# The order in which the second expert layer of a two-block model takes its sixteen experts

## The diff under test

The formula for the place of a rank changes. Ranks 1 to 7 keep the odd places 1, 3, ..., 13. Ranks 8 to 14 now go to the even places 2, 4, ..., 14, so the small half comes largest first. Rank 15 stays at place 15 and expert 0 at place 0.

```diff
-                v.tensor_scalar(alt, rank, -2.0, float(2 * NX - 2), ALU.mult, ALU.add)
+                v.tensor_scalar(alt, rank, float(NX // 2), float(3 - NX), ALU.is_ge, ALU.mult)
                 link(v.tensor_scalar(pos, rank, 2.0, -1.0, ALU.mult, ALU.add))
-                link(v.tensor_tensor(pos, pos, alt, ALU.min))
-                link(v.tensor_scalar(alt, rank, float(NX - 1), float(NX - 1), ALU.is_equal, ALU.mult))
+                link(v.tensor_tensor(pos, pos, alt, ALU.add))
+                link(v.tensor_scalar(alt, rank, float(NX - 1), -1.0, ALU.is_equal, ALU.mult))
                 link(v.tensor_tensor(pos, pos, alt, ALU.add))
```

## The program it belongs to

```python
scores = jax.nn.sigmoid(h @ w_router)                # 16 experts in 4 groups
gsel   = lax.top_k(gscore, 1)[1]                     # one group of 4 for each token
loc    = lax.top_k(cand, TOP_K)[1]                   # 2 experts of that group
wts    = wts / wts.sum(-1, keepdims=True)
out    = (silu(xb @ w1[e]) * (xb @ w3[e])) @ w2[e]   # for the tokens of expert e
y      = sum over a token's two experts of wts * out
```

## Baseline

| what | value |
|---|---|
| median of 3 runs | 2466.89 us (2464.94 to 2468.25) |
| profiled execution, span | 2466.4 us, its own time 2466.4 us |
| instructions | 42712 |
| PE busy | 2322.3 us (94%) |
| DVE busy | 1626.5 us (66%) |
| ACT busy | 946.6 us (38%) |
| POOL busy | 434.0 us (18%) |
| HBM read, written | 595.13 MB, 52.86 MB |

### Profiler output for the unedited kernel

One profiled execution on the slowest core, in us unless ns is written; L12 is line 12 of the kernel. 1 busy time (PEld: TensorE's weight loads), 2 busy tenths in 40 slices (PEclk: granted clock), 3 DMA queues, 4 the chain that ended last, 5 costly groups with the idle time before them and its releaser, 6 DMA issues.

```text
span 2466.4 us, 42712 instructions
## 1 busy us (share of the span) xinstructions
PE 2322.3 (94%) x16387; PEld 1553.6 (63%) x16388; DVE 1626.5 (66%) x2005; ACT 946.6 (38%) x1167; POOL 434.0 (18%) x461
## 2 busy tenths in 40 slices
PE   6999989999999999999969999999999899999985
PEld 2555534557788888888847887666645455555542
DVE  2899985447888888888875661677534633454544
ACT  3000013115777777777754232466421111111111
POOL 0633432220000000000020000211000223233323
PEclk9999989999999999999989999999998899999997
DMA  9111085539999999999992133212543989999997
GB/s 341 57 48 55 34 303 162 175 127 408 422 422 388 392 393 380 386 386 396 344 345 81 68 124 103 87 55 74 192 154 144 386 321 375 406 421 420 420 420 312
DMA packets 154320, 649.12 MB, mean 263 GB/s; under 512 B 27866, under 2 KB 42874, under 8 KB 99458
## 3 DMA queue, kind: packets, MB, share of 16 engines
q1 hardware_dynamic: 126912, 578.45, 59.8%
q0 software_dynamic: 16192, 57.53, 6.4%
q10 hardware_dynamic: 11138, 12.07, 1.4%
HBM read 595.13 MB, written 52.86 MB: 263 GB/s over the span
## 4 chain that ended last, share of the span: by engine, by line
PE 80%; DMA 9%; DVE 4%; issue 3%; ACT 2%; POOL 1%; SPq 1%; DVEq 0%; ACTq 0%; POOLq 0%
PE ps L970 77%; DMA arena<-in_w_dram 4%; DMA arena<-in_w_in_ab_dram 1%; DVE arena L2377 1%; PE ps L1212 1%; DMA xs_d<-arena 1%; ACT arena L1616 1%; PE ps L1190 1%; PE ps L1196 1%; DMA wx<-in_w_dram 1%; DMA arena<-h_d,uix 1%; PE ps L1059 0%; DMA buf_d<-arena 0%; POOL arena L769 0%; SPq L447 0%
## 5 line engine op out<-in xcount | busy, mean ns | idle before, releaser
L970 PE MATMUL ps<-arena 128*32 128x256 f32 (+5 forms) x10296 | 1191.1, 408 | 38.6 <-ACT arena L1616 11.0
L970 PEld LDWEIGHTS ps<-arena 128*32 128x32 f32 (+1 forms) x10296 | 652.9, 129 | 523.6 <-issue 315.4
L2430 DVE TENSOR_TENSOR wl<-wx,wh 128x2048 fp32r<-128x2048 f32 x228 | 511.6, 2286 | 24.1 <-ACT wh L1616 24.1
L1616 ACT ACTIVATE arena<-ps 128x256 f32<-128x256 f32 (+5 forms) x389 | 176.3, 478 | 865.6 <-PE ps L970 624.8
L1616 ACT ACTIVATE wh<-wx 128x2048 fp32r<-128x2048 f32 x228 | 432.6, 1915 | 84.0 <-PE ps L970 73.7
L2377 DVE COPY arena<-arena 128x2048 f32<-128x2048 f32 x180 | 223.1, 1300 | 272.5 <-PE ps L970 227.4
L970 PE MATMUL ps<-wh,xT 128*128 128x512 f32 x1184 | 380.4, 395 | 5.5 <-DVE xT L2436 3.3
L970 PEld LDWEIGHTS ps<-wh,xT 128*128 128x128 f32 x1184 | 223.2, 188 | 58.1 <-DVE xT L2436 3.7
L2499 DVE SCALAR_TENSOR_TENSOR arena<-arena,par 128x768 f32<-128x768 f32 x232 | 241.1, 1114 | 0.0
L970 PE MATMUL ps<-wl,xT 128*128 128x512 f32 x608 | 240.2, 395 | 0.0
L970 PE MATMUL ps<-wh,gT 128*128 128x512 f32 x608 | 199.4, 399 | 0.0
(11 more groups left out here) (362 smaller groups left out, 2269.8 us busy)
## 6 DMA issues: line engine op xcount, KB each, us to landing
wx<-in_w_dram SPq DMA_DIRECT2D x228, 1024.0 KB, 8.6
arena<-in_w_dram SPq DMA_DIRECT2D x192, 1024.0 KB
arena<-in_w_ada_dram SPq DMA_DIRECT2D x40, 1024.0 KB, 9.2
craw<-in_w_in_c_dram SPq DMA_DIRECT2D x8, 2048.0 KB, 9.8
buf_d<-arena POOLq DMA_DIRECT2D x1, 14848.0 KB, 57.5
arena<-buf_d POOLq DMA_DIRECT2D x19, 512.0 KB, 10.7
buf_d<-arena POOLq DMA_DIRECT2D x19, 512.0 KB, 7.9
arena<-in_w_in_ab_dram SPq DMA_DIRECT2D x8, 1024.0 KB, 12.7
```

What stands on the lines that cost most here:

```text
L970: return pe.matmul(bank_ap, lhsT, rhs, start=first, stop=last)
L1616: return act.activation(out_, in_, f, **kw)
L2430: v.tensor_tensor(wl[:, g], wx[:, g], whs[g % NH].bitcast(F32), ALU.subtract).then_inc(m["low"], 1)
```

## On the chip

The edit cost 0.67% of the run time.

The changed kernel takes 2481.97 us (median of 4 runs, 2477.80 to 2490.32), against 2467.57 for the kernel before in the same series: a ratio of 1.0067, with a 95% interval of 1.0051 to 1.0084. It is slower by some 14 us. The profiled execution has a span of 2476.2 us, and it is the fastest of the four.

A forecast was written before the change was run, and what follows sets the result against it. TensorE bounds the last stage where experts are large, the load stream where small; pauses aren't made up. Late stalls, less two old waits, put the last down sweep 18.9 us later: 2466.89 + 18.9 = 2485.8 us, range 2478 to 2493.

The forecast's parts named there:

- The units by place and the two streams: Last stage: places 0 to 6 hold 23 units instead of 20; 11.65 us a unit against 31.5 us of loads an expert.
- The pause that isn't made up: Load stream, last stage: some 14 us almost without loads between 2076 and 2090 us, never regained; one expert fits ahead.
- The stalls: TensorE waits late in the last stage: 3.2, 17.8, 8.2 and 8.2 us, the last three near 2375, 2410 and 2440.
- The start of the stage: Units 0 to 6 and places 1 and 2 up to their copies taken as the same, unit 6's down sweep at 2023.75.
- The GpSimd hits: Runs of eight copies delay GpSimd's index write and gather, 1.3 us each; two counted; rival with three more, 8%.
- the sum of 2489.7: Total time if every run of eight copies were a GpSimd hit: three more, 3.9 us later; 8%.
- The 33.3 us from the last down sweep to the end: End of the kernel, outputs, gather and norm: 33.3 us from D(40), claimed to stay.
- the cover of the last loads: End of kernel: last loads move from about 2449 to 2455 us, wanted at 2465, leaving 10 us.
- Low clock at the end: Rival, 10%: the last two down sweeps run at low clock, 3.6 us more each, giving 2493.0 us.
- The sum as a whole: Whole kernel: last down sweep 18.9 us later, end unchanged, 2466.89 + 18.9 = 2485.8 us.
- Its own range: The forecast's range without rivals, 2481 to 2491 us, from expert load times of 31.2 to 31.8 us and GpSimd hits.

The follow-up runs named there:

- half loads: Each weight load of places 1 to 15 brings only half its piece: 2449.65 us on the kernel before (ratio 0.9933), 2450.29 us on the changed one (0.9934).
- the rerun: Both kernels run again without edit: the kernel before 2464.62 us (0.9996 of its own time), the changed one 2484.12 us (ratio 1.0071).
- one_unit_late: Kernel before with the one-unit expert of place 4 and the two-unit expert of place 12 exchanged: 2472.40 us, ratio 1.0027.
- swap_2_14: Kernel before with the experts of places 2 and 14 exchanged, so place 2 has three units and place 14 two: 2474.69 us, ratio 1.0043.
- one_unit_early: Changed kernel with the experts of places 12 and 4 exchanged, so the one-unit expert is at place 4 again: 2477.05 us, ratio to before 1.0041.
- largest_at_8: Kernel before with the five-unit expert of place 1 and the three-unit expert of place 8 exchanged: 2452.78 us, ratio 0.9947.
- both_rising: Kernel before with both halves of the order smallest first: 2499.56 us, ratio 1.0136.
- shifted: Kernel before with each pair of places turned, pos = min(2 rank, 29 - 2 rank): 2464.35 us, ratio 0.9997.

## Afterwards

### Why the prediction was right, and where it was off

The forecast was slower by 18.9 us, 2486 us with a range of 2478 to 2493. Measured were 14.4 us more in the first series and a ratio of 1.0071, which is 17.5 us, in the second. Step by step:

- *The units by place and the two streams*: right. The exchange of single experts moved 6 to 39 as the rule gives it, within 1.2 us in all three cases, and with half loads the orders are equal.
- *The pause that isn't made up*: right. Expected were some 14 us between 2076 and 2090; they stand between 2066 and 2079 us, with the whole stage 10.8 us early in that execution. From the down sweep of unit 6 to the last pair of place 15 I had 427.5 us, and 2439.83 - 2012.97 is 426.9.
- *The stalls*: right within 1.1 us. Expected 3.2, 17.8, 8.2 and 8.2 us at units 31, 35, 37 and 39; measured 2.6, 16.7, 8.1 and 7.7. From unit 6 to unit 39 I had 423.1 and got 422.0 and 421.4. At the last three, the down sweep came 4.6 to 4.9 us before the last pair and not 4.4; the rows it was read from give 4.5.
- *The start of the stage*: this term was mis-sized, as zero. Units 0 to 6 were taken as the same, and unit 6 began at 2012.97 instead of 2023.75. The 9.4 us up to unit 2 are no effect of the order, as the rerun shows, but nothing absorbs them: every restart of the stream hangs on TensorE. The 1.4 us at unit 6 are an effect of the order, and the sum kept them by the words "also the 1.30 us before 2023.75". The first profile is 9.8 us longer than that of before: 9.4 less up to unit 2, 1.4 less up to unit 6, 17.7 more up to unit 39, and 2.9 more at the end (below).
- *The GpSimd hits*: the cause named for them was not enough. I had 1.3 us at unit 17; there are 0.8 at unit 13 (2095.54) and 1.6 at unit 22 (2202.10, 1.31 idle), and none at unit 6. Yet GpSimd's index write took 1.18 us there too, at 2002.81, as it did at 2012.19 in the kernel before. The Trainium skill, "SBUF — State Buffer", section "SBUF: two separate sides", says that GpSimd can't write the descriptors of its DMAs while VectorE copies float32 within SBUF. The trace agrees that GpSimd is held up in such copies, by 1.0 us in its index write. But the changed kernel has six runs of eight copies, and TensorE lost time behind two of them, so the sum of 2489.7 didn't come. In both orders these losses stand at the last unit before a place of two units (6 and 17 before, 13 and 22 after), and the exchanges fit: `one_unit_late`, with two units at place 2, loses 1.24 us at unit 6, `swap_2_14` and `one_unit_early`, with three, lose at most 0.2. Why there is open.
- *The 33.3 us from the last down sweep to the end*: the step that failed. I put the cover of the last loads at 10 us. Measured is 2476.2 - 2440.02 = 36.2 us, and 35.1 in the rerun. GpSimd's first gather of outputs stands in the two timelines like this, before and after:

```profile
2439.22 0.99 POOL L890 DMA_INDIRECT arena<-buf_d,u_slots  x1 [0.90 <-DMA buf_d<-arena]
```

```profile
2448.28 0.99 POOL L890 DMA_INDIRECT arena<-buf_d,u_slots  x1 [2.90 <-DMA buf_d<-arena]
```

It comes 6.1 us after the last down sweep's start before, and 8.3 us after it now, and it waits for a store of outputs (`buf_d`) to land, 2.90 us instead of 0.90. ScalarE issued the store of unit 39, before and after, at:

```profile
2434.60 1.80 ACTq L1736 DMA_DIRECT2D buf_d<-arena  x4
```

```profile
2441.82 1.76 ACTq L1736 DMA_DIRECT2D buf_d<-arena  x4
```

The loads of the residual stand behind the weight stream. Before, the traffic had fallen to 299 GB/s in 2433 to 2436 us and to 38 in the next 3 us. Now it is still 400 GB/s in 2440 to 2443 us and 243 in 2443 to 2446. So the cover that I worked out was for the residual's own data; what is waited for is the store, which now moves beside these loads. That the loads hold the store up is argued from this; no run took them away. The other profiles agree. In the window from 3 to 6 us after the last down sweep's start, 23 to 42 GB/s move in the seven profiles where the end takes 33.3 to 34.0 us (the two of the kernel before, `largest_at_8`, `one_unit_late`, `both_rising` and the two with half loads), and 113 to 398 GB/s in the five where it takes 35.1 to 36.2 (the two of the changed kernel, `swap_2_14`, `one_unit_early`, `shifted`). But in `shifted` and `one_unit_early` the last sweep itself waits for copies, and in `shifted` the gather waits for no store.
- *Low clock at the end*: its condition came, its price did not. Each of the three late stalls ended at a low clock: 32 records took 3.15 us at 2368.85, 3.62 at 2400.06 and 3.42 at 2431.21. But it was back for the down sweep behind it. PE's windows after:

```profile
2353.00:2372.00 19.00, 12.57 (x129) 0.68 1.01 421
2372.00:2400.00 28.00, 22.07 (x361) 0.99 1.02 421
```

The last two down sweeps took 3.66 and 3.84 us, in the rerun 4.51 for the first of them, so at most 0.9 us of the 7.2 came.
- *The sum as a whole*: 18.9 us against 18.4 to 19.2 from unit 2 to the end is closer than its terms, and that is luck. It had 1.1 us too much between units 6 and 39, and 1.4 to 1.5 too much ahead of unit 6; what comes behind the down sweep of unit 39, put at no change, was 2.3 to 2.9 us longer. Its own range was also drawn a little wide: -2.1 and -1.3 us from 2485.8 give 2482.4, not 2481.

### What to carry to other kernels

Where loads and computing share a stage with buffers for one item ahead, the time is not the larger of two sums. It is set by how the work of each item follows on the loads of the next, and a pause of the loads is lost if the rest of the stage is bound by loads. Order the items so that the running sum of computing stays close to the running sum of loading: no run of large ones, no run of small ones. That the largest should not come first, when the loads are already ahead, rests on one order that gained (`largest_at_8`) and one that gained nothing (`shifted`). From unit 6 to unit 39 the time was forecast to within 2.5 us, in all nine forecasts made here, by two recurrences from four rows of the trace (time of a unit, time of an item's loads, lag of a restart, lead at a stall).

### What was not expected of the hardware

The granted clock in the same stretch of 25 us, ahead of anything the order acts on, was 0.80 in one execution and 1.00 in another. Two sweeps differ by 4.3 us with it, and the 9.4 us by which unit 2 came earlier passed through to the end. And the load stream of 1 MiB pieces kept 5.2 to 5.3 us for two pieces in all orders, whether TensorE was busy for 131 of 132 us beside it or for 171 of 205.
